# The two sums of a state-space scan taken as identity products in PSUM, with the next tile's products ahead of the scan

### What is the reference?

```python
def s5_mixer(u, h0_re, h0_im, a_re, a_im, b_re, b_im, c_re, c_im, d_skip, log_dt, w_glu, b_glu):
    ...
    mag = jnp.exp(a_re * dt)
    ab_re = mag * jnp.cos(a_im * dt)
    ab_im = mag * jnp.sin(a_im * dt)
    ...
    bu_re = jnp.einsum('gpc,blgc->blgp', bb_re, uf)
    bu_im = jnp.einsum('gpc,blgc->blgp', bb_im, uf)
    ...
    acc_re, acc_im, hz_re, hz_im = lax.associative_scan(combine, (ar, ai, bu_re, bu_im), axis=1)
    ...
    y = (jnp.einsum('gcp,blgp->blgc', c_re.astype(f32), h_re)
         - jnp.einsum('gcp,blgp->blgc', c_im.astype(f32), h_im)
         + d_skip.astype(f32) * uf)
    y = jax.nn.gelu(y).reshape(bsz, l, SSM_WIDTH)
```

### Which lines change?

The two sums of products move from VectorE to TensorE: a product with the identity and one with the identity or its negative add up in PSUM, and the scans read PSUM. VectorE takes the four products of the next tile before the scans of this one. The inputs in PSUM now have one buffer instead of two, the products two instead of one, the sums in PSUM one. There are three rotation tiles instead of two, and the guest has two weight buffers instead of three.

```diff
-        turn_t = [st.sb(f"turn{b}", [P, 2, HIGH, LOW]) for b in range(2)]
+        turn_t = [st.sb(f"turn{b}", [P, 2, HIGH, LOW]) for b in range(3)]
+        minus = st.sb("minus", [P, P])
...
-        m = st.sb("m", [P, 4, SEQ])
-        f = st.sb("f", [P, 2, SEQ])
+        ms = [st.sb(f"m{b}", [P, 4, SEQ]) for b in range(2)]
...
-        ps_u = [[st.ps(f"ps_u{b}{j}", [P, 512]) for j in range(2)] for b in range(2)]
+        ps_u = [st.ps(f"ps_u{e}", [P, 512]) for e in range(2)]
+        ps_f = [st.ps(f"ps_f{e}", [P, 512]) for e in range(2)]
...
             for j in range(ST):
-                if j >= 2:
-                    pool.wait_ge(h_ready, j - 1)
+                if j >= 3:
+                    pool.wait_ge(h_ready, j - 2)
...
-                out = turn_t[j % 2]
+                out = turn_t[j % 3]
...
-            for j in range(ST):
+            def inputs(j):
                 k, q = divmod(j, 4)
-                if j >= 2:
-                    pe.wait_ge(input_read, j - 1)
+                if j >= 1:
+                    pe.wait_ge(input_read, j)
                 for e in range(2):
-                    last = nc.tensor.matmul(ps_u[j % 2][e][:, :], bbT[32 * q:32 * q + 32, e, k, :], uT[32 * q:32 * q + 32, k, 0:SEQ],
+                    last = nc.tensor.matmul(ps_u[e][:, :], bbT[32 * q:32 * q + 32, e, k, :], uT[32 * q:32 * q + 32, k, 0:SEQ],
                                             start=True, stop=True)
                 last.then_inc(input_ready, 1)
+
+            def sums(j):
+                m = ms[j % 2]
+                pe.wait_ge(input_read, j + 1)
+                if j >= 1:
+                    pe.wait_ge(f_read, j)
+                for e, second in enumerate((ident, minus)):
+                    nc.tensor.matmul(ps_f[e][:, :], ident[:, :], m[:, 2 * e, :], start=True, stop=False)
+                    last = nc.tensor.matmul(ps_f[e][:, :], second[:, :], m[:, 2 * e + 1, :], start=False, stop=True)
+                last.then_inc(f_ready, 1)
+
+            pe.wait_ge(minus_ready, 1)
+            inputs(0)
+            for j in range(ST):
+                if j + 1 < ST:
+                    inputs(j + 1)
                 ada.multiply(pe, j * STEPS, STEPS)
+                sums(j)
                 if j >= 1:
                     outputs(j - 1)
             outputs(ST - 1)
...
-            for j in range(ST):
-                re, im = ps_u[j % 2][0][:, :], ps_u[j % 2][1][:, :]
-                c, s = (turn_t[j % 2][:, e].rearrange("p i j -> p (i j)") for e in range(2))
+            def turned(j):
+                return [turn_t[j % 3][:, e].rearrange("p i j -> p (i j)") for e in range(2)]
+
+            def products(j):
+                re, im = ps_u[0][:, :], ps_u[1][:, :]
+                c, s = turned(j)
                 dve.wait_ge(input_ready, j + 1)
                 dve.wait_ge(turn_ready, j + 1)
+                if j >= 2:
+                    dve.wait_ge(f_ready, j - 1)
                 for n, (x, z) in enumerate(((re, c), (im, s), (im, c), (re, s))):
-                    (own if n == 3 else own.go)(V.tensor_tensor(m[:, n], x, z, ALU.mult))
+                    (own if n == 3 else own.go)(V.tensor_tensor(ms[j % 2][:, n], x, z, ALU.mult))
                 dve.sem_inc(input_read, 1)
-                own.go(V.tensor_tensor(f[:, 0], m[:, 0], m[:, 1], ALU.add))
-                own(V.tensor_tensor(f[:, 1], m[:, 2], m[:, 3], ALU.subtract))
+
+            V.tensor_scalar(minus[:, :], ident[:, :], -1.0, None, ALU.mult).then_inc(minus_ready, 1)
+            products(0)
+            for j in range(ST):
+                c, s = turned(j)
+                if j + 1 < ST:
+                    products(j + 1)
+                dve.wait_ge(f_ready, j + 1)
                 for e in range(2):
-                    (own if e else own.go)(V.tensor_tensor_scan(out=g[:, e], data0=mag[:, j:j + 1].to_broadcast([P, SEQ]), data1=f[:, e], initial=0.0,
+                    (own if e else own.go)(V.tensor_tensor_scan(out=g[:, e], data0=mag[:, j:j + 1].to_broadcast([P, SEQ]), data1=ps_f[e][:, :], initial=0.0,
                                              op0=ALU.mult, op1=ALU.add))
+                dve.sem_inc(f_read, 1)
...
-            return Conditioning(nc, ctx, a, "ada2", 4, 6, 3, cT, m_rows, ones)
+            return Conditioning(nc, ctx, a, "ada2", 4, 6, 2, cT, m_rows, ones)
```

More of the change, by code:

```diff
@@ L1539, in ssm_scan @@
         input_read = st.sem("input_read")
+        f_ready = st.sem("f_ready")
+        f_read = st.sem("f_read")
+        minus_ready = st.sem("minus_ready")
         dve_done = st.sem("dve_done")
```

### What does the profiler show before the change?

One profiled execution on the slowest core, in us unless ns is written; L12 is line 12 of the kernel. 1 busy time (PEld: TensorE's weight loads), 2 busy tenths in 40 slices (PEclk: granted clock), 3 DMA queues, 4 the chain that ended last, 5 costly groups with the idle time before them and its releaser, 6 DMA issues. The chain is left out here.

```text
span 5016.4 us, 48676 instructions
## 1 busy us (share of the span) xinstructions
PE 3551.2 (71%) x14572; PEld 2359.9 (47%) x14572; DVE 3250.3 (65%) x4087; ACT 535.5 (11%) x959; POOL 1527.3 (30%) x1193
## 2 busy tenths in 40 slices
PE   4678982454567669769212225999999999999993
PEld 0267860222111357569212123666666666666660
DVE  1728998465899531259988685665656656566565
ACT  0432210222000121022001110000000000000000
POOL 0004421400466213123157572222213222222222
PEclk7779996567677779879655557999999999999996
DMA  7644353201222113332068788999989999899987
GB/s 321 188 130 121 113 209 151 69 9 29 107 85 84 39 61 119 109 111 72 0 231 303 279 306 334 403 377 382 373 344 374 379 376 379 344 374 378 380 328 284
DMA packets 334990, 1135.34 MB, mean 226 GB/s; under 512 B 44665, under 2 KB 150713, under 8 KB 233113
## 3 DMA queue, kind: packets, MB, share of 16 engines
q0 software_dynamic: 81760, 572.78, 29.1%
q1 hardware_dynamic: 214122, 526.77, 29.1%
q10 hardware_dynamic: 39008, 34.58, 2.2%
HBM read 1096.82 MB, written 41.41 MB: 227 GB/s over the span
## 5 line engine op out<-in xcount | busy, mean ns | idle before, releaser
L2524 PE MATMUL peer_ps_y<-peer_v,peer_w 128*128 128x512 f32 x2048 | 888.5, 594 | 58.0 <-DVE peer_w L2566 52.9
L2513 PE MATMUL peer_ps_d<-dense_hT,peer_u 128*128 128x256 f32 x4096 | 892.4, 380 | 36.2 <-DMA peer_u<-in_peer_u_tiles 36.1
L2513 PEld LDWEIGHTS peer_ps_d<-dense_hT,peer_u 128*128 128x128 f32 x4096 | 780.0, 190 | 156.6 <-issue 51.7
L2589 DVE SCALAR_TENSOR_TENSOR peer_acc<-peer_ring,peer_weight,peer_acc 128x2048 f32<-128x2048 f32 x256 | 601.4, 2349 | 88.8 <-DVE peer_acc L2573 63.3
L2524 PEld LDWEIGHTS peer_ps_y<-peer_v,peer_w 128*128 128x128 f32 x2048 | 387.0, 190 | 545.8 <-issue 545.8
L2493 POOL COPY peer_place<-experts 128x3 int32 (+2 forms) x129 | 27.5, 213 | 1202.7 <-DVEq L2591 1170.8
L2374 PE MATMUL dgate_ps<-dgate_one,dgate_two 128*128 128x128 f32 x512 | 124.8, 431 | 362.2 <-POOL dgate_one L2301 319.8
L2573 DVE TENSOR_TENSOR peer_acc<-peer_acc,peer_ps_y 128x512 f32<-128x512 f32 x256 | 176.1, 688 | 275.8 <-PE peer_ps_y L2524 211.3
L2497 POOL DMA_INDIRECT peer_ring<-in_peer_v,peer_place x256 | 311.8, 1218 | 123.3 <-POOL peer_place L2493 69.6
L488 PE MATMUL inp_ps<-inp_w,hT 128*128 128x458 f32 x1536 | 323.3, 372 | 22.7 <-POOL inp_w L469 16.9
L2587 DVE CUSTOM_DVE_ANT_0 peer_ring<-peer_ring,peer_h 128x2048 f32<-128x2048 f32 x128 | 293.1, 2290 | 39.4 <-DVE peer_acc L2573 21.4
(11 more groups left out here) (372 smaller groups left out, 4570.9 us busy)
## 6 DMA issues: line engine op xcount, KB each, us to landing
peer_u<-in_peer_u_tiles SPq DMA_DIRECT2D x128, 1024.0 KB, 11.2
peer_v<-in_peer_v SPq DMA_DIRECT2D x128, 1024.0 KB, 7.5
ada_w<-in_w_ada SPq DMA_DIRECT2D x48, 2048.0 KB, 12.9
ins_raw<-in_w_in SPq DMA_DIRECT2D x64, 458.0 KB, 4.4
inp_raw<-in_w_in SPq DMA_DIRECT2D x64, 458.0 KB, 3.5
outp_raw<-in_w_out SPq DMA_DIRECT2D x32, 512.0 KB, 4.0
route_raw<-in_peer_w_q SPq DMA_DIRECT2D x32, 512.0 KB, 3.7
scratch_gate_tab<-dgate_tab ACTq DMA_DIRECT2D x2, 8192.0 KB, 47.0
```

The source lines that it names most:

```text
L2513: last = nc.tensor.matmul(ps_d[e % 2][:, 0:DT], u[e][:, k, :], hT[:, k, :], start=(k == 0), stop=(k == KD - 1))
L2524: last = nc.tensor.matmul(ps_y[q % 2 * DENSE + t][:, :], w[:, e, t * P:(t + 1) * P], v[q][:, e, :], start=(e == 0), stop=(e == FOUR - 1))
L2589: own(V.scalar_tensor_tensor(out=acc[:, t, :], in0=ring[r][:, :], scalar=weight[:, bass.ds(i * SHARE + n, 1)], in1=acc[:, t, :], op0=ALU.m ...
```

### What were the times without the change?

| | before |
|---|---|
| median of 3 runs | 5026.39 us (5018.94 to 5027.07) |
| the profiled execution's own time, and its span | 5018.24 us, 5016.4 us |
| mean granted TensorE clock over the span | 0.83 |
| TensorE, VectorE, GpSimd busy over the span | 71%, 65%, 30% |
| start of the first and the last output product of the scan (L1577) | 1311.9 us, 1700.1 us |
| VectorE's longest wait for a rotation tile, once, at the start of the scan | 9.2 us |

### What was predicted before the run?

VectorE was taken to bound the scan before, with both engines about equal after. 31 x 2.4 = 74 us saved, less about 5 us for the first scan's wait: 5026 - 69 = 4957 us, range 4932 to 4990.

### Faster or slower?

The kernel now needs 1.6% less time.

The kernel after takes 4943.32 us (median; 4934.07 to 4950.01) against 5023.20 us before: 0.984 of the time before, 95% interval 0.9821 to 0.9859, 80 us less. The profiled executions' spans are 4942.0 and 5016.4 us, 74.4 us apart.

The account below looks back on a forecast made before the run.

Parts of the forecast that it names:

- VectorE bound the scan before: Scan of the kernel before: VectorE is the bound, busy 95.93 of 100 us, TensorE 69.01 at a mean granted clock of 0.78.
- a tile's saving is the kernel's: Scan's 32 state tiles: the next stage starts when the last is done, so what a tile loses, the kernel loses.
- 69 forecast: Whole kernel: 74 us saved over 31 steps, less about 5 us for the first scan's longer wait, from 5026 us.
- The forecast's 12.5 us a tile: Scan of the kernel before: a state tile comes every 12.5 us, 31 steps in 388.2 us.
- Its 10.1 us after: Scan of the kernel after: a state tile taken at 10.1 us, 2.4 us less in each of 31 steps.
- the later start, 5 us forecast: Start of the scan: about 5 us lost because the first scan now waits for the second rotation tile as well.
- the sums are 2.6 us a tile on VectorE: VectorE in the scan: the two sums take 48.1 + 35.5 us in 32 tiles, 2.6 us a tile, which the change removes.
- VectorE would be left with 9.9 us a tile: VectorE after the change: products, scans and rotated states, with gaps and small operations, 12.5 - 2.6 = 9.9 us a tile.
- TensorE would need 9.8 us a tile and keep its clock: TensorE after the change: 20 x 0.434 + 1.1 = 9.8 us a tile, about equal to VectorE, clock staying high.
- the order hides the sums under VectorE's scans and products: TensorE's order in a tile: scans and products of VectorE lie under it, leaving TensorE hardly an idle gap.
- The way to the slower side: Third rotation tile lets GpSimd run into the rotated states: 13.5 us a tile, about 5062 us; chance of slower 0.08.
- its 4 x 0.9 us: Slower case: four rotated states of a tile take up to 1.5 us each, 4 x 0.9 us added to 9.9.

### Why was the prediction right, and where a step was off?

The main cause of the 80 us: each of the 32 state tiles of the scan takes 9.97 us instead of 12.39, because VectorE, which bound it, lost 4.3 us of work a tile (2.6 of the sums, and 1.7 because the scans now read PSUM), and TensorE, with the sums added, is full at 9.97. How the 2.42 us divide between the two losses depends on which is taken first. With the sums still on VectorE but written to PSUM, a tile took 10.72 us and the kernel 4967.8 us, ratio 0.9901 to before: 1.67 us a tile come from where an operand lies alone, and moving the sums then adds 0.75. The other way round, the sums' 2.6 us alone would leave VectorE about 9.8 us a tile (an estimate: 12.39 less 2.6), already below TensorE's 9.97. No run has the sums on TensorE and scans that read SBUF.

- That VectorE bound the scan before (busy 95.93 of 100 us) and that a tile's saving is the kernel's: right. 31 steps x 2.42 us less 6.5 us of later start are 68.6 us in the trace, against 69 forecast. That they meet so closely is in part luck. The forecast's 12.5 us a tile counted 388.2 us up to the last product of the last tile; from first product to first product it is 12.39. Its 10.1 us after was as much too high. And the later start, 5 us forecast for the wait for a second rotation tile, has another cause: the first tile's sums come behind the second tile's inputs and the guest on TensorE, partly at a granted clock of 0.50, and VectorE waits 3.81 us for them after the second rotation tile has come and its products are made.
- That the sums are 2.6 us a tile on VectorE: right for the kernel before. But 1.2 us of it was the price of GpSimd's work beside it. With GpSimd idle a sum takes 0.69 us instead of 1.1 and 1.5 in the mean.
- That VectorE would be left with 9.9 us a tile: this is the mis-sized term. With GpSimd idle in the kernel after, VectorE passed from one tile to the next in 8.13 us before TensorE held it. The forecast kept the scans at 2.05 us each; reading PSUM they take 1.21, which is 1.7 us a tile less. The time did not suffer, since TensorE's term, forecast as about equal, was the right one: as far as VectorE goes, that is luck. The forecast saw the same slowing in the sums, and even named it, but not in the scans, which also read two tensors in SBUF (the magnitude and the summed inputs). The Trainium skill, page "SBUF — State Buffer", section "Who interferes with whom", says that a VectorE instruction with two SBUF inputs contends with a GpSimd instruction that reads SBUF, and one with a single SBUF input does not, outside the modes that use both ports. By that rule the trace agrees: the products with one operand in PSUM took 683 ns in the mean in both kernels, with GpSimd at work beside them, while the sums took 1.1 and 1.5 us from SBUF instead of 0.69 with GpSimd idle, and a scan 2.05 us instead of 1.2.
- That TensorE would need 9.8 us a tile and keep its clock: right, and this term set the time. Measured were 9.97 us in the mean and 10.09 in a usual tile, TensorE busy 100 of 100 us at a granted clock of 1.00, which is the 2.4 GHz level. The forecast had the engines "about equal"; in fact VectorE has slack, 2.1 us in a usual tile, and only TensorE binds. With two of the four output products left out a tile fell to 9.29 us. The forecast did not price the guest's third weight buffer, which the change takes away: the guest's products show no idle time before them in the kernel after.
- That the order hides the sums under VectorE's scans and products: right, and it carries the gain. With the products of a tile taken just before its scans, the kernel took 5016 us where the kernel before took 5010 on the same chip, one execution each.
- The way to the slower side, GpSimd running into the rotated states: it happens, but for a few tiles and at a lower price. In the second to fourth tile the four rotated states took 3.7 us instead of 2.50, not 6: one of them took 1.75 us, one 0.85 and two 0.68. Once TensorE sets a slower pace, GpSimd is done before they begin, by 0.3 us in a tile at 1412 us. The 6 us are possible: with the products taken just before the scans, the first tile's four took 6.19 us. The forecast set the slowed states against 0.62 us for a product, which is a TensorE instruction's time; VectorE's product takes 0.68, so its 4 x 0.9 us was a little high. With GpSimd idle the kernel after took 4945 us, no less than with it.

A comparison shows what the sums on TensorE are worth by themselves: with GpSimd idle, the kernel before runs at 9.49 us a tile (4930.1 us) and the kernel after at 9.97 (4945.3 us). The intervals of the two ratios overlap, so it is the pace in the traces that shows it: without GpSimd beside it, the scan gains nothing from the change and loses 15 us (31 steps of 0.48 us).

### What carries over to other kernels?

Before pricing a VectorE instruction that stays, look at whether GpSimd works beside it and how many of its inputs lie in SBUF: the same instruction late in the trace, when GpSimd is done, shows its free price. Moving one input to PSUM can be tried before moving work to another engine; here it alone brought 1.67 of 2.42 us a tile. When work goes to TensorE, add up TensorE's tile at the full clock from rows; here that sum, not the work removed, gave the time.

### What did the runs show of the hardware?

- The two scans of a tile, 128 x 512 fp32 each, took 2.33 us from PSUM beside GpSimd's rotations, 2.34 us from SBUF with GpSimd idle, and 4.09 us from SBUF beside GpSimd's rotations: PSUM is no faster in itself. A sum of the same size with its result in PSUM and its inputs in SBUF stayed at 1.24 and 1.54 us. GpSimd pays too: its third operation of a rotation took 1.66 us in the mean before and 1.28 after.
- In the kernel after with each tile's products taken just before its scans, TensorE kept a granted clock of 0.97 to 1.00 over the 100 us stretches from 1400 to 1700 us, with a gap of 1.80 us in most tiles, busy about 84%. In the kernel after with two rotation tiles instead of three, a gap of 4.86 us went with 3.77 us for four input instructions, at a granted clock of 0.50 (the 1.2 GHz level), where a gap of 1.56 us went with 1.98 us for the same four, at 1.00 (the 2.4 GHz level).
